# Order of eviction, weight split and attention heads in the second mixer of a three-layer network

**Profile.** The page is one execution under the profiler, slowest core; times in us unless marked ns, Lnnn a source line. Parts: engine busy times, 40 slices in busy tenths (PEclk is TensorE's granted clock), DMA queues, the critical chain, the costliest instruction groups (busy, mean ns, idle before and its releaser), DMA issues. The chain is left out here.

```text
span 2153.1 us, 27379 instructions
## 1 busy us (share of the span) xinstructions
PE 2030.5 (94%) x9738; PEld 1621.4 (75%) x9738; DVE 1244.5 (58%) x1910; ACT 910.8 (42%) x1403; POOL 295.9 (14%) x380
## 2 busy tenths in 40 slices
PE   8999998999999899899999998899886889999997
PEld 6666666888888677688888867788765677888886
DVE  3666657888677656755564443788546644333333
ACT  4433735444422443444443245566437634222222
POOL 0033401000000010000000002777410000000000
PEclk9999999999999999999999999999998999999999
DMA  5511013666454322223333211111110022333331
GB/s 173 150 47 40 1 59 108 193 190 193 142 164 152 100 86 79 78 88 97 97 99 109 94 58 59 40 40 40 59 40 1 2 98 78 97 97 94 111 97 49
DMA packets 52782, 193.97 MB, mean 90 GB/s; under 512 B 5809, under 2 KB 8529, under 8 KB 52313
## 3 DMA queue, kind: packets, MB, share of 16 engines
q1 hardware_dynamic: 44824, 165.18, 24.1%
q0 software_dynamic: 7344, 27.27, 4.0%
q10 hardware_dynamic: 528, 0.40, 0.1%
HBM read 189.15 MB, written 3.68 MB: 90 GB/s over the span
## 5 line engine op out<-in xcount | busy, mean ns | idle before, releaser
L196 PE MATMUL psum<-xH,w_hi 128*128 128x512 f32 x1800 | 725.6, 403 | 46.6 <-DVE xL L1377 25.7
L196 PE MATMUL psum<-xL,w_hi 128*128 128x512 f32 x1800 | 707.0, 393 | 0.0
L196 PE MATMUL psum<-xH,w_lo 128*128 128x512 f32 x1800 | 706.6, 393 | 0.0
L166 DVE TENSOR_TENSOR w_lo<-w_raw,w_hi 128x1024 fp32r<-128x1024 f32 (+1 forms) x273 | 354.2, 1298 | 338.8 <-ACT w_hi L160 338.5
L160 ACT ACTIVATE w_hi<-w_raw 128x1024 fp32r<-128x1024 f32 (+1 forms) x273 | 303.3, 1111 | 417.0 <-PE psum L196 407.3
L196 PEld LDWEIGHTS psum<-xH,w_hi 128*128 128x128 f32 x1800 | 341.8, 190 | 146.3 <-DVE xL L1377 42.6
L196 PEld LDWEIGHTS psum<-xH,w_lo 128*128 128x128 f32 x1800 | 341.4, 190 | 72.9
L196 PEld LDWEIGHTS psum<-xL,w_hi 128*128 128x128 f32 x1800 | 342.2, 190 | 71.1 <-issue 3.9
L196 PE MATMUL psum<-hidH,w_hi 128*128 128x512 f32 x528 | 206.2, 391 | 0.0
L196 PE MATMUL psum<-hidH,w_lo 128*128 128x512 f32 x528 | 205.4, 389 | 0.0
L196 PE MATMUL psum<-hidL,w_hi 128*128 128x512 f32 x528 | 205.4, 389 | 0.0
(11 more groups left out here) (321 smaller groups left out, 2493.6 us busy)
## 6 DMA issues: line engine op xcount, KB each, us to landing
w_raw<-in_up SPq DMA_DIRECT2D x132, 512.0 KB, 3.5
w_raw<-in_down SPq DMA_DIRECT2D x48, 704.0 KB, 4.0
mod_raw<-in_mod POOLq DMA_DIRECT2D x48, 512.0 KB, 4.0
w_raw<-in_sb_in SPq DMA_DIRECT2D x26, 512.0 KB, 3.5
w_raw<-in_ev_in SPq DMA_DIRECT2D x23, 512.0 KB, 3.9
w_raw<-in_od_in SPq DMA_DIRECT2D x20, 512.0 KB, 3.5
w_raw<-in_ev_out SPq DMA_DIRECT2D x8, 512.0 KB, 3.6
w_raw<-in_od_out SPq DMA_DIRECT2D x8, 512.0 KB, 3.5
```

What stands on the lines that cost most here:

```text
L166: nc.vector.tensor_tensor(w_lo[:, s % SPLIT, 0:w.cols], raw[:, s, 0:w.cols], w_hi[:, s % SPLIT, 0:w.cols].bitcast(F32), ALU.subtract).then ...
L196: mm = nc.tensor.matmul(acc, a[:, slot % SPLIT, cut], b[:, k0 + k, :], start=start and n == 0, stop=stop and n == 2)
```

**Starting point.**

- time, median of 3 runs: 2157.14 us (2154.75 to 2157.61)
- the profiled execution: time, span: 2154.75 us, 2153.1 us
- mean granted TensorE clock: 0.982
- TensorE busy over the span: 2030.5 us (94%)
- VectorE, ScalarE, GpSimd busy: 58%, 42%, 14%
- 1370 to 1530 us (projection and recurrence): TensorE busy: 152.5 of 160 us
- 1530 to 1610 us (heads normed and turned): TensorE busy: 64.1 of 80 us, granted clock 0.90 and 0.89
- 1630 to 1710 us (attention): TensorE busy: 64.6 of 80 us, granted clock 0.83, 0.91, 1.00, 1.00

**Task.**

```python
def latent_attention(qx, kx, vx, kc, vc):
    keys = jnp.concatenate([kc, kx], axis=1)     # 256 context + 512 own tokens
    vals = jnp.concatenate([vc, vx], axis=1)
    ...
        s = jnp.einsum('bqkgd,bnkd->bkgqn', q, keys).astype(jnp.float32) * scale
        p = jax.nn.softmax(s, axis=-1)
        return jnp.einsum('bkgqn,bnkd->bqkgd', p.astype(vals.dtype), vals)

def gla_chunked(q, k, v, logf, s0):
    ...
        b = jnp.cumsum(lf, axis=-2)
        diff = b[:, :, :, None, :] - b[:, :, None, :, :]
        decay = jnp.where(mask, jnp.exp(jnp.minimum(diff, 0.0)), 0.0)
        A = jnp.einsum('bhtk,bhsk,bhtsk->bhts', qc, kc, decay)
        o = jnp.einsum('bhts,bhsv->bhtv', A, vc) + jnp.einsum('bhtk,bhkv->bhtv', qc * jnp.exp(b), S)

def second_block(...):
        px = jnp.split(hx @ w_in[l], IN_SPLIT_IDX, axis=-1)
        pc = jnp.split(hc @ w_in[l], IN_SPLIT_IDX, axis=-1)
        ...
        x = x + mx[2] * (jnp.concatenate([att_x, hg_x], axis=-1) @ w_out[l])
```

**Change tried.** Four pieces of code move or are rewritten, all in the second mixer. ScalarE's copies out of bank 5 (v_out, kd_out) go behind the exponential, the copy of the diagonal and the preparation of the same iteration, where they stood ahead of them. VectorE's subtraction that makes w_lo at the end of a chunk goes ahead of the recurrence's work of that iteration, where it stood behind it. Attention takes the four query heads of one key/value head one after the other, where the two key/value heads alternated. With that, each call of values makes 6 products of 256 columns into one half of the partitions, where it made 12 of 128 columns that alternated between the halves.

```diff
--- before.py
+++ after.py
@@ -2228,13 +2228,6 @@
                 def decays(n):
                     if n is None:
                         return
-                    for half in range(2):
-                        hd = due(n, 4 + half, 2 * LEVELS, HG)
-                        if hd is not None:
-                            v_out(hd, half)
-                        u = due(n, 6 + half, LEVELS, U7)
-                        if u is not None:
-                            kd_out(u, half)
                     if 0 <= n < JOBS:
                         act.wait_ge(g["diff"], n + 1)
                         d = dec[:, n % 4, :]
@@ -2245,6 +2238,13 @@
                     u = due(n, 1, LEVELS, U7)
                     if u is not None:
                         prepare(u)
+                    for half in range(2):
+                        hd = due(n, 4 + half, 2 * LEVELS, HG)
+                        if hd is not None:
+                            v_out(hd, half)
+                        u = due(n, 6 + half, LEVELS, U7)
+                        if u is not None:
+                            kd_out(u, half)
                     hd = due(n, 22, 2 * LEVELS, HG)
                     if hd is not None:
                         o_out(hd)
@@ -2425,12 +2425,12 @@
                 for p in range(len(PARTS)):
                     if p == 0:
                         self.low(dve, 0, 0, True)
+                    if p in ENDED and ENDED[p] + SPLIT < w.n:
+                        self.low(dve, 0, ENDED[p], True)
                     if p in (2, 3):
                         dve.wait_ge(sec_par, 64)
                         nc.vector.tensor_copy(level_mask[p - 2][:, :], masks_in[p - 2][:, :])
                     gla(job(p - AHEAD))
-                    if p in ENDED and ENDED[p] + SPLIT < w.n:
-                        self.low(dve, 0, ENDED[p], True)
                     if p in GAINS:
                         head_gain(GAINS[p])
                     if p - 1 in TURNS:
@@ -2636,7 +2636,7 @@
                         mm.then_inc(b["v_turned"], 1)
 
                 def logits(u):
-                    i, r, kv = u // 8, (u // 2) % 4, u % 2
+                    i, kv, r = u // 8, (u // 4) % 2, u % 4
                     if u >= 2:
                         pe.wait_ge(b["exp"], u - 1)
                     elif u == 0:
@@ -2674,16 +2674,15 @@
 
                 def values(n):
 
-                    r = n % 4
+                    kv, half = (n // 2) % 2, n % 2
                     if n == 0:
                         pe.wait_ge(g["rstd"], 2 * HG - 1)
                     pe.wait_ge(b["prob_out"], turns(2 * n + 1))
                     if n % 4 == 0 and n:
                         pe.wait_ge(b["o_lo"], n // 4)
                     for j in range(KT):
-                        for kv in range(2):
-                            mm = nc.tensor.matmul(bank[7][rows(kv), blk(r)], vall[:, j, kv * HD:(kv + 1) * HD],
-                                                  pT2[:, j, 2 * (n % 2) + kv, :], start=j == 0, stop=j == KT - 1)
+                        mm = nc.tensor.matmul(bank[7][rows(kv), half * 2 * P:(half + 1) * 2 * P], vall[:, j, kv * HD:(kv + 1) * HD],
+                                              pT2[:, j, 2 * half:2 * half + 2, :], start=j == 0, stop=j == KT - 1)
                     mm.then_inc(b["pv"], 1)
 
                 for u in range(U2 + HIGH):
```

**Outcome.** Slower: a run takes 1.2% more time than it did.

The changed kernel takes 2182.4 us (median; 2180.35 to 2182.81) where the kernel before takes 2155.9 us beside it: the ratio is 1.0122, 95% interval 1.0107 to 1.0139, about 26 us slower. The direction was forecast; the size, 2166 us in 2150 to 2178, was not.

The account below looks back on a forecast made before the run. TensorE was taken to bound the stretch where the change acts, stopping where bank 5 is not copied out. The terms +13 +3 -4 -1 gave 11 us, a little absorbed in later waits: 2166 us, range 2150 to 2178.

Parts of the forecast that it names:

- late copies: Recurrence: TensorE waits for bank 5 copies behind the exponential; five at chunk boundaries +13 us, some seven on short parts +3 us.
- the heads: Where heads are turned: earlier w_lo brings VectorE's product with the sine up to 1.2 us earlier in four waits, 4 us less.
- Attention gives nothing: Calls of values: twelve passes of twice the columns move as many columns as 24 of 128, so no time changes.
- The 1 us that the prediction took off at the start of attention: Start of attention: the new order of heads relaxes one wait, under 1 us, counted as -1 us.
- The way named for the other side: Copies stay hidden as VectorE runs ahead; earlier w_lo removes most of the heads' 10.5 us waits: 2149 us; chance of faster 0.25.

**Why the prediction was right in direction and wrong in size.**

The prediction said 2166 us, from +16 us for late copies, -4 us for the heads and -1 us for attention. The kernel took 2182 us. The recurrence grew by 24.6 us, the heads shrank by 11.7 us and attention grew by 14.0 us. The first two terms missed by 8.6 us one way and 7.7 us the other; that they nearly cancel is luck, and it leaves attention's 15 us as about the whole miss. The main causes are two: moving ScalarE's copies behind the exponential (alone 2171.5 us for 2156.1), made worse by the earlier subtraction that makes w_lo, and products into the two halves of the partitions that no longer overlap (that attention part alone 2168.7 us for 2156.1).

**Attention gives nothing: this step failed, and it decided the miss.** The prediction took the 0.06 us that a pass of 128 columns has in a call of 1.53 us for its cost, so that twelve passes of 256 columns would cost the same. But 0.06 us was the pace of two streams at once: neighbouring products went to different halves of the partitions and overlapped. With all products of a call in one half it took 2.80 us in the changed kernel. With nothing changed but the order of the loops, so that the six products of one half come together, the 24 passes took 2.45 us and the kernel 2166.5 us. Over 16 calls, 2.80 less 1.53 us is 20 us of TensorE's work; its busy time in attention grew by 18.7 us, 4.7 us of which were idle before, so the stretch grew by 14.0 us. The 1 us that the prediction took off at the start of attention was not kept: with the attention part alone the second of two waits for the split queries, 0.96 us, was gone, but the next wait, for an exponential, went from 2.57 to 3.87 us. The Trainium skill, TensorEngine Tiling (Array Packing), section Tiling Modes, states that different tiles of the array can load weights and multiply in parallel, and its Overview puts the gain for a dimension of 64 at up to twofold; the trace agrees: a pair of passes took the 0.109 us that one pass takes alone, and the call was 1.83 times as long with the products of 256 columns and 1.60 times with the order of the loops alone.

A sign stood in the trace of the kernel before. The 128-column passes of the values began 0.055 us apart on average (1.53 us less the 0.27 us of the last record, over 23), and in the single records they begin in pairs, 0.006 us apart. The transposes of attention beside them, also 128 columns each, but into all the partitions, came at 0.109 us: four of them took 0.60 us. The same columns at half the spacing means two streams, not a cheap pass.

**The late copies: the mechanism was right, two sizes were off.** The prediction followed the chain w_hi, w_lo, differences, exponential, copy at one chunk boundary and expected 3.6 us more of waiting there; the wait went from 1.34 to 4.02 us, 2.7 us more. It gave the two differences up to 1.06 us each (at that length they would end 0.3 us later than it wrote); they took 0.41 us each in the changed kernel, while the subtraction took 1.47 us for 1.21. In both traces a difference took 0.39 to 0.43 us wherever GpSimd stood still, as it did here, and up to 1.5 us where GpSimd worked beside it. All waits for these copies were to grow by 16 us and grew by 17.6 us (4.9 to 22.5), but not as they were counted: five of 2 to 3.6 us and seven of half a microsecond were expected; three grew by 2.0 to 2.8 us, to 4 us and more, and eight new ones took 0.8 to 1.8 us, 10.2 us together. That the total came so close is in part luck. The term for the stretch was still too small, for it grew by 24.6 us: beside 17.4 us more of idle time the same products took 7.2 us longer, as the mean granted clock fell from 0.98 to 0.94. The timeline of TensorE behind that wait of 4.02 us in the changed kernel:

```profile
1459.47 0.63 PE L196 MATMUL psum<-xH,w_lo 128*128 128x512 f32 x1
1459.90 0.63 PE L196 MATMUL psum<-xH,w_hi 128*128 128x512 f32 x1
```

The start-to-start time is 0.43 us, where products of 512 columns elsewhere in this trace follow each other at 0.23 us. The windows of 2 us around it, whose third figure from the end is the granted clock:

```profile
1454.00:1456.00 2.00, 0.14 (x2) 0.00 (x0) 1.17 (x1) 0.80 (x1) 1.22 (x2) 1.00 0.00 0
1456.00:1458.00 2.00, 0.00 (x0) 0.00 (x0) 2.00 (x5) 1.00 (x2) 0.29 (x1) 0.64 0.34 61
1458.00:1460.00 2.00, 1.84 (x6) 1.58 (x7) 2.00 (x3) 0.01 (x1) 2.00 (x2) 0.50 0.49 201
1460.00:1462.00 2.00, 2.00 (x6) 1.55 (x5) 1.16 (x2) 0.81 (x2) 0.54 (x1) 0.50 0.00 0
1462.00:1464.00 2.00, 2.00 (x9) 1.63 (x8) 0.00 (x0) 0.09 (x1) 0.00 (x0) 0.66 0.00 0
```

TensorE stands still, the clock goes to half (1.2 of 2.4 GHz), and the work behind the wait runs on at half for about 5 us more. The Trainium skill, TensorE: Matmul & The Clock Gate, Part 1, names the same two levels; the trace agrees with granted values of 0.50 and 1.00.

**The two moves were added up, but they work on each other.** Alone, the earlier w_lo left the recurrence at 185.6 us and the later copies brought it to 200.4 us; together, in the changed kernel, it took 210.2 us. Where the copies stand ahead of the exponential, a late difference delayed no copy: with w_lo moved alone the waits for copies came to 4.4 us, 4.9 us before. Behind it, the wait at the chunk boundary above lasts 2.75 us with the copies moved alone, and 4.02 us with w_lo ahead of the differences as well. Behind the 2.75 us the two transposes took 0.41 us, at full clock; behind the 4.02 us they took 0.66 us. (At a second boundary the half clock stood already behind 2.73 us.) Over the stretch the granted clock was 0.97 with the copies moved alone and 0.94 with both moves, and TensorE's busy time 180.0 and 182.8 us.

**The heads: right in sign, three times too small.** The prediction took 4 us off, up to 1.2 us for each of four waits on the product with the sine. With w_lo moved alone the stretch lost 13.4 us (89.0 to 75.6) and the kernel 11.7 us. The waits for the sine fell from 10.5 to 6.0 us, about the 4 us of the prediction; what it left out is a wait for the copy of a mean, which fell from 4.1 to 2.1 us, and the granted clock, which rose from 0.90 to 1.00 and took 6.9 us off TensorE's busy time. The clock had been left out of the recurrence's term too.

**The way named for the other side** was that the earlier w_lo would take out most of the waits of the heads while the copies stayed hidden, for 2149 us. The first half of it happened in time, if not in that way: the earlier w_lo alone gave 2144.4 us, 0.9949 of the kernel before, but it took out 4.5 of the 10.5 us of waits for the sine, and the clock gave more. The copies did not stay hidden.

**What to carry to other kernels.**

Before a product's cost is read off a group's time, compare the spacing of its records with that of products of the same size into all partitions: if it is closer, two streams overlap, and an order that sends neighbours to one half loses it. An in-order engine that feeds the critical one should do what is ready (a copy out of a shared bank) ahead of what waits for a third engine; moving that third engine's work later then makes every such wait longer. Count a wait of TensorE of some microseconds with the stretch at half clock that the trace shows behind it, and a wait taken out likewise: here that was 7.2 of 24.6 us and 6.9 of 13.4 us.

**What the runs showed of the hardware that was not expected.**

Twelve products of 64 output partitions and 128 columns took 1.53 us when they alternated between the halves and 2.45 us when they did not. Products of twice the columns took 2.80 us for the same columns in all. Where a call went over from one half to the other, the starts of its records fit that the last four passes of the one ran beside the first of the other. Where the heads are turned, waits of 4.1, 3.6 and 3.6 us went with a granted clock of 0.90 over the stretch; with w_lo moved alone these three were 2.1, 1.9 and 1.8 us, and it was 1.00.
